# Streaming the later adaLN weight columns in 128-column blocks between iterations of the main loops

### What does this kernel compute?

```python
mod = silu(c) @ w_ada + b_ada                       # 6144 columns = 48 blocks of 128
shift1, scale1, gate1, shift2, scale2, gate2 = split(mod, 6)
h  = rmsnorm(x, norm1_g) * (1 + scale1) + shift1    # blocks 0-15
z  = h @ w_in                                       # mixers A and B, two merge gates
merged = sigmoid(zga) * (o_a @ w_branch_a) + sigmoid(zgb) * (o_b @ w_branch_b)
x  = x + gate1 * (merged @ w_out)                   # blocks 16-23
h2 = rmsnorm(x, norm2_g) * (1 + scale2) + shift2    # blocks 24-39
g, u = split(h2 @ w_ffn_in, 2)
x  = x + gate2 * ((silu(g) * u) @ w_ffn_out)        # blocks 40-47
```

### What was edited?

Blocks 4 to 11 are taken out of the ring. Their columns become 32 blocks of 128 columns, numbered 16 to 47. They go through a buffer of their own with two slots of 256 KB, laid over `q32`, a tile that only the head stage uses. Each is fetched one call ahead and takes 8 matmuls with two columns. Two are consumed ahead of each of the four pooling groups, one after each of the first 16 iterations (block, token group) of the merge loop, and one after each of the first 8 iterations of the first FFN product.

```diff
+        q32, q32o, _ = alloc("q32", [128, 2, 512], F32)
+        minir = nc.alloc_sbuf_tensor_at("minir", [128, 2, KC * 128], BF16, offset=base + q32o)
...
-            if h_ >= 1:
-                ada_blk(3 + h_)
...
-        ada_blk(7)
...
-            if n_ < 2:
-                ada_blk(8 + n_)
...
-            if b < 2:
-                ada_blk(10 + b)
...
+        mini = {"next": 16}
+
+        def mini_issue_upto(c):
+            while mini["next"] <= min(c, 47):
+                cc = mini["next"]
+                sl_ = cc % 2
+                dst = minir[:, sl_, :].rearrange("p (a b) -> p a b", a=KC)
+                dma("pool", dst, wview(w_ada_d, cc * 128, 128), [], [B("q32", sl_)], ("mini", sl_))
+                mini["next"] += 1
+
+        def mini_consume(c):
+            mini_issue_upto(c + 1)
+            sl_ = c % 2
+            pt, pb = ps()
+            for kc in range(KC):
+                mm(pt[:, 0:2], minir[:, sl_, kc * 128:(kc + 1) * 128], scT[:, :, kc], kc == 0, kc == KC - 1,
+                   [B("q32", sl_), B("scT")], [pb])
+            ts("dve", modT[:, c, :], pt[:, 0:2], badaT[:, c:c + 1], None, ALU.add, ALU.bypass, [pb] + SM, [MB(c)])
...
-            if hh < 3:
-                adaln_block(4 + hh)
...
-        adaln_block(7)
         for g in range(4):
+            mini_consume(16 + 2 * g)
+            mini_consume(17 + 2 * g)
...
-            if n_ < 2:
-                adaln_block(8 + n_)
-            if n_ == 1:
-                make_G(G2, g2c, 32, "2")
+                it_ = n_ * 3 + tg
+                if it_ < 16:
+                    mini_consume(24 + it_)
+                if it_ == 15:
+                    make_G(G2, g2c, 32, "2")
...
-            if b < 2:
-                adaln_block(10 + b)
+                    it_ = j * 3 + tg
+                    if it_ < 8:
+                        mini_consume(40 + it_)
```

More of the change, by code:

```diff
@@ L336, in build_nc @@
         off[0] = max(off[0], R0 + FC * T * 2)
-        q32, _, _ = alloc("q32", [128, 2, 512], F32)
+        q32, q32o, _ = alloc("q32", [128, 2, 512], F32)
+        minir = nc.alloc_sbuf_tensor_at("minir", [128, 2, KC * 128], BF16, offset=base + q32o)
         LFt, _, _ = alloc("LFt", [128, 2, 2, 520], F32)
```

### What does the profiler show before the change?

One profiled execution on the slowest core, in us unless ns is written; L12 is line 12 of the kernel. 1 busy time (PEld: TensorE's weight loads), 2 busy tenths in 40 slices (PEclk: granted clock), 3 DMA queues, 4 the chain that ended last, 5 costly groups with the idle time before them and its releaser, 6 DMA issues.

```text
span 1060.0 us, 13344 instructions; the slowest of 8 cores (1046.5 to 1060.0 us)
## 1 busy us (share of the span) xinstructions
PE 724.1 (68%) x4107; PEld 397.9 (38%) x4168; DVE 347.0 (33%) x689; ACT 274.2 (26%) x461; POOL 265.4 (25%) x342
## 2 busy tenths in 40 slices
PE   1549473473473434944669999377599999999945
PEld 1324232231231212411335555143355555555523
DVE  0134346446346354201224444531122222111134
ACT  1356845335335301111112210441011111000012
POOL 4011337236237132100122202610221211111141
PEclk8559776586586555867889999698899999999966
DMA  8982221421421313595565654026856666376212
GB/s 170 178 134 20 20 51 31 50 51 31 50 51 30 50 28 52 146 229 131 70 60 55 64 74 49 3 39 78 80 53 68 59 61 62 38 73 60 28 80 119
DMA packets 150772, 73.60 MB, mean 69 GB/s; under 512 B 113840, under 2 KB 142896, under 8 KB 150704
## 3 DMA queue, kind: packets, MB, share of 16 engines
q0 software_dynamic: 126784, 44.57, 38.0%
q1 hardware_dynamic: 23920, 28.19, 9.0%
HBM read 109.44 MB, written 7.86 MB: 111 GB/s over the span
## 4 chain that ended last, share of the span: by engine, by line
PE 57%; DMA 10%; DVE 9%; issue 8%; POOL 7%; ACT 7%; POOLq 0%; SPq 0%; DVEq 0%; ACTq 0%
PE ps L419 54%; DMA pstr<-poolA 5%; DVE Xb L409 4%; PE ps L423 3%; POOL sbf L405 2%; ACT rstd L398 2%; POOL sqb L402 2%; DMA ring<-wffin 1%; DMA ring<-w_ada 1%; ACT sqb L398 1%; DMA ytok<-x 1%; DMA ring<-wbb 1%; DVE xT L409 1%; DVE ntmp L409 1%; DVE BBt L723 1%
## 5 line engine op out<-in xcount | busy, mean ns | idle before, releaser
L419 PE MATMUL ps<-hT,ring 128*128 128x512 bf16 (+1 forms) x1790 | 354.7, 358 | 48.0 <-DMA ring<-wffin 21.4
L419 PEld LDWEIGHTS ps<-hT,ring 128*128 128x128 bf16 x1824 | 183.4, 102 | 208.4 <-issue 66.6
L402 DVE TENSOR_TENSOR actT<-ps,ntmp 128x512 bf16<-128x512 f32 (+1 forms) x66 | 39.7, 603 | 172.6 <-PE ps L419 170.0
L419 PE MATMUL ps<-actT,ring 128*128 128x512 bf16 (+1 forms) x520 | 94.9, 343 | 0.4
L398 ACT ACT_TABLE_LOAD x35 | 44.9, 1283 | 189.6 <-PE ps L419 175.5
L395 POOL DMA_DIRECT2D ring<-w_in x34 | 30.1, 895 | 224.5 <-PE ps L419 224.5
L405 POOL TENSOR_SCALAR sbf<-Xb,csc 128x128 bf16<-128x128 f32 x140 | 70.2, 512 | 56.0 <-DVE Xb L409 53.1
L395 POOL DMA_DIRECT2D ring<-wffin x44 | 38.6, 894 | 173.8 <-PE ps L419 173.8
L398 ACT ACTIVATE ntmp<-ps 128x512 f32<-128x512 f32 (+1 forms) x66 | 34.6, 526 | 175.9 <-PE ps L419 175.5
L419 PEld LDWEIGHTS ps<-actT,ring 128*128 128x128 bf16 x528 | 51.7, 98 | 43.5
L409 DVE SCALAR_TENSOR_TENSOR Xb<-Xb,csc,ps 128x128 f32<-128x128 f32 x140 | 47.3, 343 | 60.8 <-POOL sbf L405 31.5
(11 more groups left out here) (94 smaller groups left out, 786.2 us busy)
## 6 DMA issues: line engine op xcount, KB each, us to landing
ring<-w_ada POOLq DMA_DIRECT2D x12, 1024.0 KB, 11.0
ring<-wffin POOLq DMA_DIRECT2D x44, 256.0 KB, 6.5
ring<-w_in POOLq DMA_DIRECT2D x32, 256.0 KB, 6.9
pstr<-poolA SPq DMA_DIRECT2D x4, 2048.0 KB, 22.3
ring<-wffout POOLq DMA_DIRECT2D x8, 704.0 KB, 7.6
ytok<-x SPq DMA_DIRECT2D x10, 512.0 KB, 8.5
y<-ytok SPq DMA_DIRECT2D x10, 512.0 KB, 2.6
s0t<-s SPq DMA_DIRECT2D x40, 64.0 KB, 1.9
```

Source lines behind the costliest of these rows:

```text
L402: P.add(eng, lambda h, o=out, a=a, b=b, op=op: h.tensor_tensor(o, a, b, op), reads, writes)
L419: P.add("pe", lambda h, o=out, l=lhsT, r=rhs, s=start, e=stop: h.matmul(o, l, r, start=s, stop=e), reads, writes)
```

### How long did it take before?

| what | value |
|---|---|
| median of the runs | 1061.49 us |
| profiled execution, its own time | 1061.57 us |
| its span (slowest core) | 1060.0 us; cores 1046.5 to 1060.0 us |
| mean granted TensorE clock of the slowest core | 0.798 of full speed |
| TensorE matmul busy | 724.1 us (68%) |
| VectorE / ScalarE / GpSimd busy | 347.0 / 274.2 / 265.4 us |
| chain that ended last: PE / DMA / issue | 57% / 10% / 8% |
| adaLN ring transfers | 12, 1024.0 KB each, 11.0 us to landing |

### Faster or slower?

Faster: a run takes 2.7% less time than it did.

The changed kernel takes 1038.75 us (median of 11 runs, 1030.17 to 1061.26); the kernel before, run again beside it, 1064.96 us. Its ratio to the kernel before is 0.9733, with a 95% interval of 0.9692 to 0.9774: 2.7% faster, some 28 us.

What follows compares the result with a forecast made beforehand. TensorE was taken as the bound in the merge loop and first FFN product, except at adaLN blocks in the two-slot ring. 1061.5 - 47 - 4 + 7 + 13 + 8 gave some 1038 us, 1020 to 1054 us in 8 cases of 10.

Steps and rivals of the forecast that it cites:

- The removed waits and the low clock behind them: Merge loop and first FFN product: 37.8 us of TensorE waits and about 9 us of lower clock go, 47 us.
- Head stage: In the head stage, the three adaLN blocks and their handovers give perhaps 4 us more, an estimate.
- Small matmuls: Small blocks' matmuls break up the merge and first FFN loops: some 0.3 us in each of 24 iterations, 7 us added.
- New waits in the merge loop: Merge loop: 16 us of DMA against 13 to 14 us of TensorE adds 2.5 us for more than five blocks, 13 us.
- New waits in the first FFN product: First FFN product: 3 us iterations, transfers landing in about 6.5 us, last small block behind a large one; about 8 us added.
- Pooling stage as before: The pooling stage waits for its matrix as before; no term for it in the sum.
- The rival of the prediction: Merge loop: small transfers behind large pieces, nearly every iteration waits 2 to 3 us, 35 us or more lost; 0.42 within 2%.

### Why was the prediction right, and which of its terms were not?

The prediction gave 1038 us, 2.2% less; measured were 1038.75 us and 2.7% less. The main cause was forecast and came; that the time agrees to 1 us is in part luck, since two of the terms were off in opposite directions and the kernel before, run again, was itself 3.5 us slower than the 1061.49 us that the sum began with.

The main cause of the gain is the place that an adaLN block held in the two-slot weight ring. While it held one slot, the next large block had to wait for the other, which TensorE was still reading, and its landing then lay open on the path. This was forecast, and the runs show it from both sides. With the adaLN transfers in the merge loop and the first FFN product left out but their places kept, TensorE still waited 40.7 us there for large blocks. With four empty places put back into the changed kernel, nothing moved or computed in them, 40.2 us of such waits returned and the kernel was some 39 us slower than the changed one. With only the two blocks of the first FFN product taken out of the ring the kernel was 1.5% faster than before, and norm 2 with that product fell from 248.0 to 234.1 us.

Term by term (stage times are means of cores 4 to 7):

- *The removed waits and the low clock behind them, 47 us.* Putting the places back cost 41.5 us in the two stages (22.9 in the merge loop, 18.6 in the first FFN product), and that is already net of about 6 us of small-block waits (core 4: 10.3 us against 4.1) that shrank at the same time. So the term had about the right size. The clock was part of it: over the first 64 us of the merge loop the granted clock was 0.84 before and 0.97 after, 1.00 being the 2.4 GHz level.
- *Head stage, 4 us.* Measured 3.4 us up to the end of the pooling projection. That is near the noise: two other kernels with this stage as before took 443.7 and 446.7 us for it, three with it as changed 440.7 to 441.7 us.
- *Small matmuls, 0.3 us each, 7 us.* Eight such matmuls delay the next large one by 0.21 us; 24 times that is 5 us.
- *New waits in the merge loop, 2.5 us in each of more than five blocks, 13 us.* This is the first step that failed. The load had been sized rightly: in the four blocks from 515 to 576 us the DMA share was 1.06 to 1.18, on average 16.7 us of transfers a block, and 16 had been forecast. But the prediction took what these exceed TensorE's 13 to 14 us by as a wait in every block. A share above 1.00 says that times of packets overlap, so their sum was no bound for the block. The waits for small blocks were 4.2, 1.3, 3.4 and 2.0 us in the whole stage on cores 4 to 7. The loop began with its second large block and two small blocks already issued (from 491 to 496 us), and only small blocks issued right behind four large pieces came late, on core 4 three of four: 2.3, 1.3 and 0.6 us. Without the small transfers the stage fell by 4.1 us, not 13.
- *New waits in the first FFN product, 8 us.* Measured 6.1, 6.1, 7.5 and 5.3 us on the four cores, the longest for the last small block behind a whole large one, as forecast.
- *Pooling stage as before, 0 us.* The second step that failed. The forecast was that TensorE would go on waiting for the pooling matrix (24.4 us on core 4). It waited 28.5 us for small blocks in its place, and without their transfers the stage was 14.2 us shorter. The net change is small and unsure: 3.7 us more in the mean, from 4.7 us less to 9.7 us more on single cores, and 56.2 us, as before, in the kernel with the empty places, whose pooling stage is the changed one. The old kernel paid a similar price that its waits hid behind the matrix's name: leaving out the transfers of the four later adaLN blocks, one of which ran in this stage, shortened it by 9.3 us.

The two errors partly cancelled. By stages the sum came to -31.8 us on cores 4 to 7; the slowest core, which sets the time, gained 28 us. The rival of the prediction, that nearly every merge iteration would wait behind large pieces and leave 1054 us, did not come: on core 4 three of sixteen iterations waited.

The pooling stage shows two queues on the same engines: DMA share 1.01 from 440 to 501 us, with the matrix on a hardware queue and the small blocks on the software queue. The Trainium skill ("DMA: Bandwidth & Descriptors", section "Queues, rings and completion order") says that a DMA engine takes turns, packet by packet, between the queues that have work for it; by that rule either stream slows the other. The traces agree so far: taking one stream away shortened the stage, by 9.3 us before the change and by 14.2 us after it. They do not separate this from the order in which TensorE takes the blocks: with the small blocks taken behind the pooling matmuls in place of ahead of them the stage took 56.0 us, against 60.0 and 56.2 us in two kernels with the order unchanged, and the kernel's ratio to the one before (0.9593 to 0.9755) overlapped that of the changed one (0.9692 to 0.9774). That split stays open.

### What carries over to other kernels?

In a ring of two slots, a block that takes little compute can lay bare the landing of the block behind it, whatever it weighs (here some 10 us for each of four); look in the trace for a wait on a large block right behind a short group of matmuls, and give the short work a buffer of its own. What is then streamed beside the loop should be priced by stage: here it cost 4 us in a merge loop that had 13 us of matmuls to hide a block's transfers, 8 us where iterations are short, and 10 to 14 us in a stage that was waiting for DMA already. A wait that carries one transfer's name may be paid for by another, and only leaving a transfer out shows which.

### What did the runs show of the hardware?

The small transfers move the same bytes at a higher price. On core 4 the software queue moved 44.57 MB before and after, but in 126,784 packets before and 151,744 after, and its packets' time rose from 38.0% of 1060.0 us to 42.7% of 1028.7 us, from 403 to 439 us of all 16 engines. The Trainium skill ("DMA: Bandwidth & Descriptors", section "Specifications") asks for at least 512 B in a transfer for line rate; the packets under 512 B, of all queues, rose from 113,840 to 146,992. The time went up as that rule would have it. It went up too with only the two blocks of the first FFN product made small, where no pooling matrix is on its way beside them: 133,024 packets and 420 us on core 4, 8 to 19 us more than before on cores 4 to 7.

Behind a wait of 2.3 us in the merge loop the granted clock of core 4 was 0.63, a mean between the 1.2 and 2.4 GHz levels (0.50 and 1.00), over the next 4.5 us (527.5 to 532.0 us), while TensorE was busy throughout. From 514 to 524 us, ahead of the wait, it had been 1.00, and it was 1.00 again over 564 to 602 us, in spite of a wait of 0.6 us inside that stretch. Core 6 shows the same: 0.62 over the 4.5 us behind a wait of 2.4 us. Behind the waits of 1.0 to 1.4 us of that loop (one each on cores 4, 5 and 7) the clock stayed at 1.00, the 2.4 GHz level. What in a wait decides this no run here shows.
